# Router of a mixer and MoE layer: weights stationary in four column groups of TensorE, tokens moving, and a product that folds the four sums

**Profiler page.** One profiled execution on the slowest core, in us unless ns is written; L12 is line 12 of the kernel. 1 busy time (PEld: TensorE's weight loads), 2 busy tenths in 40 slices (PEclk: granted clock), 3 DMA queues, 4 the chain that ended last, 5 costly groups with the idle time before them and its releaser, 6 DMA issues.

```text
span 1432.6 us, 19261 instructions
## 1 busy us (share of the span) xinstructions
PE 1282.1 (89%) x6488; PEld 1028.3 (72%) x6488; DVE 919.3 (64%) x1400; ACT 675.7 (47%) x1055; POOL 221.8 (15%) x146
## 2 busy tenths in 40 slices
PE   4899999999996898989999973999999999999960
PEld 2679888888884556778878863777777777777750
DVE  5521111111015666666768877899999999999968
ACT  3511111222125776861021121677777777777743
POOL 0000000000000000000000000243444444444420
PEclk9999999999997999999999985999999999999995
DMA  9420112223324451013352356969992739367335
GB/s 360 147 79 30 59 30 59 89 81 103 100 91 169 177 185 60 1 31 103 118 201 103 133 216 257 347 214 371 373 372 62 234 72 365 85 199 254 81 76 215
DMA packets 105342, 225.72 MB, mean 158 GB/s; under 512 B 15764, under 2 KB 37524, under 8 KB 103240
## 3 DMA queue, kind: packets, MB, share of 16 engines
q1 hardware_dynamic: 91144, 188.20, 36.8%
q0 software_dynamic: 7632, 27.79, 8.2%
q10 hardware_dynamic: 6512, 9.01, 1.7%
HBM read 189.78 MB, written 35.20 MB: 157 GB/s over the span
## 4 chain that ended last, share of the span: by engine, by line
PE 84%; DVE 10%; DMA 3%; issue 2%; ACT 1%; SPq 0%; DVEq 0%; ACTq 0%; POOLq 0%
PE ps L1458 19%; PE ps L1460 19%; PE ps L1459 19%; PE ps L1732 4%; PE ps L1733 3%; PE ps L1736 3%; PE ps L1541 3%; DMA A<-in_ada_w_dram 2%; PE ps L1606 2%; PE ps L1566 2%; DVE sig L1362 1%; PE ps L1526 1%; PE ps L1592 1%; PE ps L1722 1%; PE ps L1421 1%
## 5 line engine op out<-in xcount | busy, mean ns | idle before, releaser
L883 ACT CAST RH<-EXP 128x1024 fp32r x312 | 328.2, 1053 | 127.8 <-PE ps L1460 60.8
L1334 DVE TENSOR_TENSOR RL<-EXP,RH 128x1024 fp32r<-128x1024 f32 x312 | 364.8, 1216 | 1.8 <-ACT RH L883 1.5
L978 DVE TENSOR_TENSOR WL<-WR,WH 128x2048 fp32r<-128x2048 f32 x20 | 45.8, 2291 | 236.4 <-ACT WH L748 236.4
L1458 PE MATMUL ps<-hTh,WH 128*128 128x512 f32 x480 | 187.9, 392 | 1.7 <-DVE hTl L993 1.7
L1459 PE MATMUL ps<-hTh,WL 128*128 128x512 f32 x480 | 187.7, 391 | 0.0
L1460 PE MATMUL ps<-hTl,WH 128*128 128x512 f32 x480 | 187.6, 391 | 0.0
L1458 PE MATMUL ps<-RH,xTh 128*128 128x512 f32 x416 | 163.6, 393 | 4.6 <-DVE RL L1334 4.6
L1459 PE MATMUL ps<-RH,xTl 128*128 128x512 f32 x416 | 162.8, 391 | 0.0
L1460 PE MATMUL ps<-RL,xTh 128*128 128x512 f32 x416 | 162.7, 391 | 0.0
L663 POOL COPY idx_c<-idx_u 128x1 uint32<-128x1 uint32 x1 | 0.4, 365 | 779.2 <-DVE idx_u L1293 779.2
L1458 PEld LDWEIGHTS ps<-hTh,WH 128*128 128x128 f32 x480 | 90.8, 189 | 21.3 <-issue 2.4
(11 more groups left out here) (310 smaller groups left out, 2349.3 us busy)
## 6 DMA issues: line engine op xcount, KB each, us to landing
EXP<-in_exp_w_dram SPq DMA_DIRECT2D x45, 2048.0 KB, 13.2
A<-in_ada_w_dram SPq DMA_DIRECT2D x8, 2048.0 KB, 14.1
WR<-in_w_in_dram SPq DMA_DIRECT2D x14, 1024.0 KB, 5.5
gates<-gst ACTq DMA_DIRECT2D x32, 256.0 KB, 2.0
A<-in_ada_w_dram SPq DMA_DIRECT2D x8, 1024.0 KB, 8.4
gin<-gates SPq DMA_DIRECT2D x32, 256.0 KB, 2.8
xs<-in_x_dram SPq DMA_DIRECT2D x4, 1024.0 KB, 10.3
WOR<-in_w_out_dram SPq DMA_DIRECT2D x2, 2048.0 KB, 7.6
```

Source lines behind the costliest of these rows:

```text
L883: nc.scalar.copy(RH[ch % 4][:, :], EXP[:, bass.ds(off + ch * 1024, 1024)]).then_inc(chunk_hi, 1)
L978: v.tensor_tensor(WL[ci % 2][:, :], WR[ci % 2][:, :], WH[ci % 2][:, :].bitcast(F32), ALU.subtract).then_inc(w_lo, 1)
L1334: v.tensor_tensor(RL[ch % 4][:, :], EXP[:, bass.ds(off + ch * 1024, 1024)], RH[ch % 4][:, :].bitcast(F32), ALU.subtract).then_inc(chunk_lo, 1)
L1458: mm(out_, lh, rh, start=first, stop=False)
```

**Old kernel.**

| what | before |
|---|---|
| time, median of 3 runs (lowest to highest) | 1433.71 us (1431.09 to 1435.02) |
| profiled execution: time, span | 1434.39 us, 1432.6 us |
| mean granted TensorE clock, share of full speed | 0.954 |
| busy: PE, DVE, ACT, POOL | 89%, 64%, 47%, 15% |
| chain that ended last: PE, DVE, DMA | 84%, 10%, 3% |

**Reference program.**

```python
def route(ht, router_w, router_b):
    scores = jax.nn.sigmoid((ht @ router_w).astype(jnp.float32))     # (1024, 1024) @ (1024, 16)
    biased = scores + router_b.astype(jnp.float32)
    grp = biased.reshape(T, N_GROUPS, EXPERTS_PER_GROUP)
    grp_score = jnp.sum(lax.top_k(grp, TOP_K)[0], axis=-1)
    g_idx = jnp.argmax(grp_score, axis=-1)
    within = jnp.take_along_axis(grp, g_idx[:, None, None], axis=1)[:, 0]
    _, local = lax.top_k(within, TOP_K)
    e_idx = g_idx[:, None] * EXPERTS_PER_GROUP + local
    w = jnp.take_along_axis(scores, e_idx, axis=1)
    return e_idx, w / jnp.sum(w, axis=-1, keepdims=True)

x = layer_norm(ALPHA * x + gate * mixer(h, ...), ln_g[l, 0], ln_b[l, 0])
h = layer_norm(x) * (1.0 + scale) + shift
y = moe(h, router_w, router_b, exp_w1[l], exp_w3[l], exp_w2[l])      # route, then experts
```

**Change tried.** Each of the eight router products now has 32 columns of weights as its stationary operand (16 of them zero) and 128 tokens moving. Product k writes partitions 32j to 32j + 31 of the bank with j = k mod 4, so four partial sums stand under each other, with experts on partitions and tokens on columns. ScalarE copies this 128 x 128 block to SBUF (`part`), and one matmul with `part` stationary and `fold` moving (128 x 16, four identity blocks below each other) adds the four sums and turns them, into columns 16s to 16s + 15 of another bank. VectorE's copies to `lg` are gone, the Sigmoid reads PSUM, and VectorE builds `fold` ahead of the stage. In each tile ScalarE's new copy stands behind its scaling of `X2`, and the fold ahead of the next transposes.

```diff
         xin = at("xin", 140, [P, 1, D])
         h2 = at("h2", 160, [P, 2, D])
         h2T = at("h2T", 200, [P, NK, P])
-        rwz = at("rwz", 4, [P, 16, NE])
-        lg = at("lg", 206, [P, NT, NE])
+        rwz = at("rwz", 4, [P, NK, 32])
 
         cst = packed(5, 8)
         lower = cst("lower", [P, P])
...
         tokid = cst("tokid", [P, NT])
         rbias = cst("rbias", [P, NE])
         mul8 = cst("mul8", [P, 8])
+        fold = cst("fold", [P, NE])
+        part = cst("part", [P, P])
 
         keep = packed(204, 206)
         w64 = keep("w64", [P, 2, MAXBLK])
...
                                                 sem("h2_out"))
         h2T_mm, h2T_ev, rout_mm, rout_ev, rwp_v = (sem("h2T_mm"), sem("h2T_ev"), sem("rout_mm"), sem("rout_ev"),
                                                    sem("rwp_v"))
+        logit_mm = sem("logit_mm")
         rt_in, route, route_a, rank_mm, idx_mm, tabs = (sem("rt_in"), sem("route"), sem("route_a"), sem("rank_mm"),
                                                         sem("idx_mm"), sem("tabs"))
         exp_in, exp_ready, x2_out = [sem(f"exp_in_{n}") for n in ("w1", "w3", "w2")], sem("exp_ready"), sem("x2_out")
...
                 if m in (4, 8):
                     load_chunk(NPC + 2 + (m // 4 - 1))
 
-            for dst, src in [(rwz[:, 0:NK, :], router_w.rearrange("(k p) e -> p k e", p=P)), (lower[:, :], lower_h),
+            for dst, src in [(rwz[:, :, 0:NE], router_w.rearrange("(k p) e -> p k e", p=P)), (lower[:, :], lower_h),
                              (iota[:, :], iota_h), (rev[:, :], rev_h),
                              (before[:, :, :], before_h.rearrange("p (a b) -> p a b", a=NE)),
                              (tokid[:, :], tokid_h), (rbias[:, :], bass.AP(router_b.tensor, 0, [[0, P], [1, NE]]))]:
...
                 for k in range(NK):
                     nc.scalar.copy(WOH[n][:, k, :], WOR[n][:, k, :]).then_inc(wo_hi, 1)
 
+            def part_take(s):
+
+                act.wait_ge(rout_mm, s + 1)
+                if s >= 1:
+                    act.wait_ge(logit_mm, s)
+                nc.scalar.copy(part[:, :], bank(6, P)).then_inc(rout_ev, 1)
+
             for t in range(NT):
                 act.wait_ge(post_v, POST * t + 6)
                 nc.scalar.activation(rstd[:, 0:1], rstd[:, 0:1], ACT.Sqrt).then_inc(post_a, 1)
...
                 nc.scalar.activation(rstd[:, 1:2], rstd[:, 1:2], ACT.Sqrt).then_inc(post_a, 1)
                 act.wait_ge(post_v, POST * t + 14)
                 nc.scalar.activation(X2[:, t, :], X2[:, t, :], ACT.Copy, scale=ALPHA).then_inc(x2_scaled, 1)
+                if t >= 1:
+                    part_take(t - 1)
                 act.wait_ge(h2T_mm, t + 1)
-                if t >= 1:
-                    act.wait_ge(rout_mm, t)
                 nc.scalar.copy(h2T[:, :, :].rearrange("p k q -> p (k q)"), bank(4, BANK, 2)).then_inc(h2T_ev, 1)
 
-            act.wait_ge(rout_ev, NT)
-            nc.scalar.activation(s_[:, :, :], lg[:, :, :], ACT.Sigmoid).then_inc(route_a, 1)
+            part_take(NT - 1)
+            act.wait_ge(logit_mm, NT)
+            nc.scalar.activation(s_[:, :, :].rearrange("p t e -> p (t e)"), bank(7, P), ACT.Sigmoid).then_inc(route_a, 1)
 
             act.wait_ge(tabs, 2)
             nblk = act.value_load(nblk_i[0:1, 0:1], min_val=16, max_val=31)
...
                 for k in range(NK):
                     dve.wait_ge(wo_hi, 8 * n + k + 1)
                     v.tensor_tensor(WOL[n][:, k, :], WOR[n][:, k, :], WOH[n][:, k, :].bitcast(F32), ALU.subtract).then_inc(wo_lo, 1)
-            v.memset(rwz[:, NK:16, :], 0.0).then_inc(rwp_v, 1)
+            v.memset(rwz[:, :, NE:32], 0.0).then_inc(rwp_v, 1)
+            v.tensor_tensor(fold[:, :], ident[:, 0:NE], ident[:, 32:32 + NE], ALU.add).then_inc(rwp_v, 1)
+            for j in (2, 3):
+                dve.wait_ge(rwp_v, j)
+                v.tensor_tensor(fold[:, :], fold[:, :], ident[:, 32 * j:32 * j + NE], ALU.add).then_inc(rwp_v, 1)
             dve.wait_ge(rows_in, 80)
             v.tensor_scalar(rowA[:, 3, :], rowA[:, 3, :], 1.0, None, ALU.add).then_inc(rows_one, 1)
             dve.wait_ge(rows_one, 1)
...
                     if wait:
                         dve.wait_ge(post_v, n[0])
 
-                if t >= 2:
-                    dve.wait_ge(y_zero, 64) if t == 2 else None
-                    dve.wait_ge(rout_mm, t - 1)
-                    v.tensor_copy(lg[:, t - 2, :], ps[:, 6 * BANK:6 * BANK + NE]).then_inc(rout_ev, 1)
                 X, Hh = X2[:, t, :], h2[:, t % 2, :]
                 dve.wait_ge(y_mm, 2 * t + 2)
                 st_(v.tensor_tensor(X, bank(2 * (t % 2), BANK, 2), rowA[:, 0, :], ALU.mult))
...
             ro(v.tensor_scalar(mul8[:, :], iota[:, 0:8], 128.0, None, ALU.mult), False)
             ro(v.tensor_scalar(iota128[:, :], iota[:, 0:MAXBLK], 128.0, None, ALU.mult), False)
             ro(v.tensor_scalar(tok1[:, :], tokid[:, :], 1.0, None, ALU.add), False)
-            for t in range(NT - 2, NT):
-                dve.wait_ge(rout_mm, t + 1)
-                v.tensor_copy(lg[:, t, :], ps[:, 6 * BANK:6 * BANK + NE]).then_inc(rout_ev, 1)
 
             dve.wait_ge(route_a, 1)
             ro(v.tensor_tensor(bi[:, :, :], s_[:, :, :], b3(rbias[:, :], NE), ALU.add))
...
                                              Ol[:, 4 * g + k, half], k == 0, k == 3)
                     last.then_inc(merge_mm, 1)
 
-            rwf = rwz[:, :, :].rearrange("p k e -> p (k e)")
             pe.wait_ge(merged, 80)
             def route_rows(s):
 
                 pe.wait_ge(h2T_ev, s + 1)
                 if s == 0:
-                    pe.wait_ge(rwp_v, 1)
+                    pe.wait_ge(rwp_v, 4)
                     pe.wait_ge(rt_in, 16 * 7)
                 if s >= 1:
                     pe.wait_ge(rout_ev, s)
                 for k in range(NK):
-                    last = mm(bank(6, P), h2T[:, k, :], rwf[:, k * NE:k * NE + P], start=(k == 0), stop=(k == NK - 1))
+                    j = k % 4
+                    last = mm(ps[32 * j:32 * j + 32, 6 * BANK:6 * BANK + P], rwz[:, k, :], h2T[:, k, :], start=(k < 4), stop=(k >= 4),
+                              skip_group_check=True)
                 last.then_inc(rout_mm, 1)
+
+            def route_sum(s):
+
+                pe.wait_ge(rout_ev, s + 1)
+                mm(ps[:, 7 * BANK + s * NE:7 * BANK + (s + 1) * NE], part[:, :], fold[:, :], start=True, stop=True).then_inc(logit_mm, 1)
 
             for t in range(NT + 1):
                 rows = slice(t * P, (t + 1) * P)
...
                         last.then_inc(y_mm, 1)
                     if t >= 2 and n == 0:
                         route_rows(t - 2)
+                if t >= 2:
+                    route_sum(t - 2)
                 if t >= 1:
                     s = t - 1
                     pe.wait_ge(post_v, POST * (s + 1))
...
                         last = nc.tensor.transpose(ps[:, 4 * BANK + k * P:4 * BANK + (k + 1) * P], h2[:, s % 2, k * P:(k + 1) * P], ident[:, :])
                     last.then_inc(h2T_mm, 1)
             route_rows(NT - 1)
+            route_sum(NT - 1)
 
             pe.wait_ge(route, MASK_READY[0])
             flat = lambda a: a.rearrange("p t e -> p (t e)")
```

**Predicted.** The prediction took TensorE to bound the kernel around the change; 3.0 us from six periods plus 0.3 us from the tail made 3.3 us, giving 1430.6 us, range 1426.5 to 1435.0.

**After the run.** Change in run time: -0.38%.

| what | before | after |
|---|---|---|
| time, median of 7 runs each (lowest to highest) | 1433.61 us (1431.09 to 1435.83) | 1426.71 us (1425.04 to 1430.82) |
| ratio to before, 95% interval | | 0.9962 (0.995 to 0.9975) |
| profiled execution: time, span | 1434.39, 1432.6 us | 1430.67, 1428.8 us |
| router, 16 passes in the stream, in the last tile | 1.78, 3.79 us | 0.57, 1.12 us |
| period of a tile | 13.59 us | 12.81 us |

The change is faster by 0.38%, about 5.4 us by the ratio and 6.9 us by the medians. The forecast was 1430.6 us, 3 us of gain, with a range of 1426.5 to 1435.0 us; the measured median lies 0.2 us inside its fast end, and a gain of more than 0.3% had been given a chance of 0.32.

What follows compares the result with a forecast made beforehand.

Steps and rivals of the forecast that it cites:

- All four groups at once: Router in the stream: if all four column groups ran together, router some 0.5 us, kernel about 1426.5 us.
- TensorE sets the time of the stream, and VectorE has about 2 us of slack: Tile stream, 796 to 810 us: every chain piece is a matmul, so a shorter router reaches the chain in full.
- Eight products give 9 passes x 0.107 = 0.97 us: Router of each tile: neighbouring products overlap by a pass, as read from branch B's score product; 0.8 us less than 1.78.
- The fold 0.22 us and perhaps 0.1 us for the change between tilings: Each tile: two added passes behind a full weight load, plus tiling change, leaving 0.5 us net gain.
- Six periods give 3.0 us: Stream of tiles: 0.5 us net saved in each of six periods, 3.0 us in all.
- ScalarE's copy done before the fold wants it: Within a tile period: ScalarE's copy is done near 801.1 us, before the fold is wanted at 803.
- The tail gains 0.3 us: Behind the last tile: half-clock router saves 1.7 us, but copy (0.3) and table load (1.28, hiding the fold) leave 0.3.

**Why the forecast had the direction and half of the gain.**

**The main cause.** The router's eight products, 16 fp32 passes for a tile, run in four column groups of TensorE at once. The 16 passes fell from 1.78 to 0.57 us in each tile and from 3.79 to 1.12 us in the last one, where the granted clock is 0.50. A tile's period fell by 0.78 us with it. That the concurrency does it, and not the exchange of the stationary and the moving operand, was shown by keeping the exchange and taking the groups away: with all products in one group the passes took 1.86 us and the kernel 1438.59 us, slower than before by 0.47% (0.3 to 0.65%; 0.37% by the medians); with two groups they took 1.00 us. Moving 16 columns instead of 128 in the kernel before left the passes at 1.69 us and the time at 1434.42 us, so fewer moving columns alone gained nothing. All four groups at once was a case that the forecast named, with a router of some 0.5 us and a kernel of about 1426.5 us, but it stood at the fast end of the range and not in its middle.

**"TensorE sets the time of the stream, and VectorE has about 2 us of slack": right.** The period fell from 13.59 to 12.81 us, and VectorE still waited for TensorE in six tiles, 8.5 us in all, 1.4 us a tile.

**"Eight products give 9 passes x 0.107 = 0.97 us": this step failed.** This was the size of the router, and the term that made the forecast half of the gain. It was taken from a score product of the second attention, two products in two row groups, 0.63 us for four passes of 256 columns, and read as three passes: only the borders of neighbouring products overlap. The router took 0.57 us. The three kernels with 1, 2 and 4 groups took 1.86, 1.00 and 0.57 us, which is 0.14 us plus 0.107 us for each pass of one group (16, 8 and 4). With the two products of a group issued one behind the other it was 0.59 us, so a busy group does not hold up the products for the others.

One size could not tell three passes from two and an entry. The score product of the first attention has the same form in more sizes, and in the kernel before its chain shows four passes of 128, 256, 384 and 512 columns:

```profile
467.69 0.42 PE ps L1541 x4
470.37 0.63 PE ps L1541 x4
473.59 0.85 PE ps L1541 x4
508.63 1.06 PE ps L1541 x4
```

with the shapes in the timeline, here of the first and the last of them:

```profile
467.62 0.49 PE L1541 MATMUL ps<-Ka,Qa 64*128 64x128 f32 x4
508.56 1.13 PE L1541 MATMUL ps<-Ka,Qa 64*128 64x512 f32 x4
```

Each 128 columns more cost 0.21 us, which is two passes of 0.107 and not three (0.32): the two row groups run at once, behind an entry of 0.21 us. With 512 columns it took 1.11 us in two other places, still well below the 1.28 of three passes. The trace of the kernel before thus already spoke against the step.

A nearer row stood in the trace of the kernel before, too: the adaLN product, whose stationary operand is also 32 columns wide and goes round the four column groups. The chain of waits of the kernel before:

```profile
465.84 1.85 PE ps L1421 x16
```

and the forms of that line (durations in ns min/median/max, first and last start in us):

```profile
L1421 PE MATMUL ps<-A,csil x192: 592/592/1062, 23.4 to 546.0; 128*32 128x512 f32 x192
```

Sixteen fp32 passes of 512 moving columns took 1.85 us. Taken in proportion to the columns, one such pass is four times the 0.107 us of 128 columns, 0.43 us, so one after the other they would be 6.8 us and, with neighbours overlapping at borders alone, 9 x 0.43 = 3.9 us. Four passes in each of four groups and 0.14 us are 1.85 us, which is what stands there. The same sum gives 0.57 us for the router. The duration of a single record did not tell it: a router pass is 273 ns in one, two and four groups alike. The time of the whole burst in the chain did.

The Trainium skill, "TensorEngine Tiling (Array Packing)", Key Properties, says that different tiles can run their weight loads and matmuls in parallel. The traces agree: 1.86, 1.00 and 0.57 us with one, two and four groups.

**"The fold 0.22 us and perhaps 0.1 us for the change between tilings": the sum was right, its parts were not.** In the chain the fold took 0.13 us and the transposes behind it 0.05 us more. The product behind the router, the next one of the output projection, took 0.43 us instead of 0.23; it does so with one group too, so these 0.20 us do not depend on the number of groups. What they are stays open. The Trainium skill, "TensorEngine Tiling (Array Packing)", Key Properties, says that a change of tiling mode drains TensorE. The 0.20 us here fit that, but with 16 columns moving in the kernel before, where no tiling changes, the same product took 0.34 us, so a part may be a weight load that the short passes ahead of it do not cover; the runs do not separate the two. Together 0.38 us against 0.32 forecast.

**"Six periods give 3.0 us": 4.46 us.** This miss follows from the one above. With 0.78 us a period instead of 0.5 six periods make 4.7. Some 0.3 us are lost at the last transposes. The forecast had ScalarE's copy done before the fold wants it; that held in the stream, but not here. ScalarE copies the sums of the tile before only behind its scaling of the residual, and with no output projection left to cover it, TensorE waited for that copy and then made the fold: the transposes started at 853.97 us, 0.40 us after VectorE's result was there, against 0.06 us before the change.

**"The tail gains 0.3 us": 1.48 us.** The router of the last tile took 1.12 us at half clock, not 2.1, by the same step that failed above. That is 1.0 us more gained than forecast; another 0.18 us, forecast nowhere, lie in the last transposes, which took 1.80 us instead of 1.98 behind the fold, and why is not shown. The rest was right: the new copy took 0.27 us, and the table load of 1.28 us then stood between it and the Sigmoid with the fold hidden under it. With that copy moved to VectorE the load ran under the matmuls again, and the Sigmoid started 1.01 instead of 1.60 us behind the router. The Trainium skill, "ScalarE: Activation LUTs", Step-by-step: what each stage is for (Table-load gate), says that the load is placed right before the activation that needs it. The traces agree as to the order: in all of them it follows the last ScalarE instruction ahead of the Sigmoid. It does not wait for the Sigmoid's input: in the kernel before it started at 858.58 us and the Sigmoid at 862.63.

**The sum.** Forecast 3.0 + 0.3 = 3.3 us; the stage gained 4.46 + 1.48 = 5.94 us, and the medians 6.9 us. The stretch from the Sigmoid to the end differs between the profiled executions of these kernels by up to 2 us (569.2 us after the change, 570.0 before, 571.4 with the other order of products), and the start of the changed stage by up to 5 us, so nothing between 5.4 and 6.9 us is assigned to the change beyond those 5.94.

**What to carry to other kernels.**

A product with few output columns cost full passes here whichever operand was narrow; it became cheap when the narrow one was stationary and its parts went to different column groups, and then the fullest group set its time. Before sizing such a step look in the trace for a burst of the same kind (the adaLN product here), take its length from the chain and divide by passes, and don't trust the duration of single records. Read a row in several sizes before dividing it into passes: one size fits more than one story. When a ScalarE instruction is added ahead of an activation with a table of its own, look at where the table load goes: here that cost 0.6 us of the stage, and a copy on the idle VectorE took it back, as the trace shows; the time of one run could not.

**What the runs showed of the hardware that was not expected.**

- Column groups worked on their fp32 passes independently: 0.14 us plus 0.107 us for each pass of 128 columns in the fullest group, with two products of a group adjacent (0.59 us) or four apart (0.57 us).
- Two row groups did the same in the kernel before: four fp32 passes of 128, 256, 384 and 512 columns took 0.42, 0.63, 0.85 and 1.06 to 1.11 us, which is 0.21 us and two passes.
- Passes of 128 stationary and 16 moving columns took as long, 0.106 us, as those with 128 moving, 0.111 us.
- The granted clock between 40 and 60 us was 0.64 in one execution and 0.91 in another, ahead of everything that was changed. The stage started between 760.17 and 765.15 us, nearly as much as the whole gain. That stretch does not decide it alone: with 0.66 there the kernel before with 16 columns moving started the stage at 760.83 us; its clock from 430 to 480 us was 0.90, against 0.83 before and after the change.
